# Finer first loads, squares off the first keys' path, and the token norm moved behind the first queries

## What was changed

The first two key panels are loaded and split in three pieces of 2, 3 and 3 blocks, where it was two halves of 4. Block 0 of x is loaded and split in two: its first 344 columns, and the rest; TensorE takes the first column group of block 0 for both panels first. The scaling of the core's own columns (`xg`) goes from ScalarE, one small operation per block, to VectorE, one operation for all blocks at the end. ScalarE squares a block one block later, and VectorE adds the last two squares after `xg`. `norm` is a step of its own between the first queries (`qa` 0) and the first values (`v` 0), and `bc` goes behind `v` 0; so VectorE's root of the token variances moves as well. TensorE begins with 8 products of ones that nothing reads. A gap of 1352 elements in the buffers' layout keeps `qt` off the columns that are then still in use.

```diff
 C3 = T // 3
+WARM_UP = 8
...
-    s = [("kk", 0), ("qa", 0), ("bc", 0), ("v", 0), ("vt", 0), ("v", 1), ("ro", 0), ("v", 2), ("v", 3), ("ro", 1)]
+    s = [("kk", 0), ("qa", 0), ("norm", 0), ("v", 0), ("bc", 0), ("vt", 0), ("v", 1), ("ro", 0), ("v", 2), ("v", 3), ("ro", 1)]
...
-ROOTS = [step for step in SCHEDULE if step[0] in ("kk", "aN", "oN", "rN", "rsN", "hN", "fN")]
+ROOTS = [step for step in SCHEDULE if step[0] in ("norm", "aN", "oN", "rN", "rsN", "hN", "fN")]
...
+    def piece(x, b):
+        return flat(x[:, PIECES[b][0]:PIECES[b][1]])
+
+    def sp_load_piece(sp, h, b):
+        sp.dma_start(piece(raw(h), b), panel_source(h)[:, PIECES[b][0] * P:PIECES[b][1] * P]).then_inc(piece_loaded[2 * b + h], 16)
+
+    def act_high_piece(act, h, b):
+        act.wait_ge(piece_loaded[2 * b + h], 16)
+        nc.scalar.copy(piece(w_h[:, h], b), piece(raw(h), b)).then_inc(piece_high, 1)
+
+    def dve_low_piece(dve, h, b):
+        dve.wait_ge(piece_high, 2 * b + h + 1)
+        nc.vector.tensor_tensor(piece(w_l[:, SLOT[h]], b), piece(raw(h), b), piece(w_h[:, h], b).bitcast(F),
+                                ALU.subtract).then_inc(piece_low, 1)
...
+                for group in ((0,), (1, 2)) if k == 0 else ((0, 1, 2),):
+                    for h in range(2):
+                        if group[0] == 0 and k == 0:
+                            take_wide(pe, ("ka", h))
+                        panel = w_h[:, h], w_l[:, SLOT[h]]
+                        for j, (part_w, part) in enumerate(((0, 0), (0, 1), (1, 0))):
+                            for b, (first, _) in enumerate(PIECES):
+                                if k == first and group[0] == 0 and part == 0:
+                                    pe.wait_ge(piece_low if part_w else piece_high, 2 * b + h + 1)
+                            if h == 0 and part_w == 0:
+                                pe.wait_ge((x_high, x_split)[part], k + 2 if k else 1 + (group[0] > 0))
+                            for c in group:
+                                last = pe.matmul(wide_thirds(("ka", h))[:, c, :], panel[part_w][:, k, :],
+                                                 x_hl[:, k, part, c * C3:(c + 1) * C3], start=k == 0 and j == 0,
+                                                 stop=k == KD - 1 and j == 2)
+                        if k == KD - 1:
+                            last.then_inc(wide_full, 1)
+            values_of_sample(0)
+
+        def warm_up():
+
+            pe.wait_ge(ones_set, 1)
+            for _ in range(WARM_UP):
+                pe.matmul(single(("vs", 0))[:, 0:P], ones[:, :], ones[:, :], start=True, stop=True)
...
-        def norm():
+        def norm(_):
...
+        warm_up()
...
         nc.scalar.activation(rstd_tok[:, :], tok_var[:, :], ACT.Sqrt)
-        act_high_half(act, 0, 0)
-        next_panel[0] = 2
-        for k in range(KD):
-            if k == 1:
-                act_high_half(act, 0, 1)
-            act.wait_ge(x_loaded[k], 16)
-            nc.scalar.activation(x_hl[:, k, 0, :], x_raw[:, k, :], ACT.Copy, scale=gain(0, k)).then_inc(x_high, 1)
-            if k < 2:
-                act_high_half(act, 1, k)
+        def high_part(k, cols):
+            nc.scalar.activation(x_hl[:, k, 0, cols], x_raw[:, k, cols], ACT.Copy, scale=gain(0, k)).then_inc(x_high, 1)
+
+        def square(k):
             if k >= 2:
                 act.wait_ge(x_summed, max(1, k - 2))
             nc.scalar.activation(x_sq[:, k % 2, :], x_raw[:, k, :], ACT.Square).then_inc(x_squared, 1)
-            last = nc.scalar.activation(xg[:, k, :], x_raw[:, k, own_cols], ACT.Copy, scale=gain(0, k))
-        last.then_inc(xg_ready, 1)
-        act.wait_ge(half_high, 4)
+
+        act_high_piece(act, 0, 0)
+        act.wait_ge(x_first, 16)
+        high_part(0, slice(0, C3))
+        act_high_piece(act, 1, 0)
+        act.wait_ge(x_loaded[0], 16)
+        high_part(0, slice(C3, T))
+        for k in range(1, KD):
+            act.wait_ge(x_loaded[k], 16)
+            high_part(k, slice(0, T))
+            if k == 1:
+                act_high_piece(act, 0, 1)
+                act_high_piece(act, 1, 1)
+            square(k - 1)
+            if k == 2:
+                act_high_piece(act, 0, 2)
+                act_high_piece(act, 1, 2)
+        square(KD - 1)
+        next_panel[0] = 2
+        act.wait_ge(piece_high, 2 * len(PIECES))
...
+        def low_part(k, cols):
+            v.scalar_tensor_tensor(x_hl[:, k, 1, cols], x_raw[:, k, cols], gain(0, k), x_hl[:, k, 0, cols].bitcast(F), ALU.mult,
+                                   ALU.subtract).then_inc(x_split, 1)
+
+        def add_squares(k):
+            dve.wait_ge(x_squared, k + 1)
+            if k >= 2:
+                dve.wait_ge(x_summed, k - 1)
+            a = x_sq[:, 0, :] if k == 1 else x_acc[:, :]
+            v.tensor_tensor(x_acc[:, :], a, x_sq[:, k % 2, :], ALU.add).then_inc(x_summed, 1)
+
+        dve_low_piece(dve, 0, 0)
+        for group, cols in enumerate((slice(0, C3), slice(C3, T))):
+            dve.wait_ge(x_high, group + 1)
+            low_part(0, cols)
+            if group == 0:
+                dve_low_piece(dve, 1, 0)
+        for k in range(1, KD):
+            dve.wait_ge(x_high, k + 2)
+            low_part(k, slice(0, T))
+            if k < 3:
+                dve_low_piece(dve, 0, k)
+                dve_low_piece(dve, 1, k)
+            if k < KD - 1 and k >= 2:
+                add_squares(k - 1)
+        for k in range(KD):
+            dve.wait_ge(x_loaded[k], 16)
+        v.tensor_tensor(xg[:, :, :], x_raw[:, :, own_cols], con["gains"][:, 0:KD].unsqueeze(2).to_broadcast([P, KD, NO]),
+                        ALU.mult).then_inc(xg_ready, 1)
+        add_squares(KD - 2)
+        add_squares(KD - 1)
         next_panel[0] = 2
+        dve.wait_ge(piece_low, 2 * len(PIECES))
...
         sp.dma_start(con["gains"][:, :], ins["gains"]).then_inc(gains_loaded, 16)
-        sp_load_half(sp, 0, 0)
-        for k in range(KD):
+        sp_load_piece(sp, 0, 0)
+        sp.dma_start(x_raw[:, 0, 0:C3], ins["x_t"][0][:, 0:C3]).then_inc(x_first, 16)
+        sp_load_piece(sp, 1, 0)
+        sp.dma_start(x_raw[:, 0, C3:], ins["x_t"][0][:, C3:]).then_inc(x_loaded[0], 16)
+        for k in range(1, KD):
             sp.dma_start(x_raw[:, k, :], ins["x_t"][k]).then_inc(x_loaded[k], 16)
-            if k == 0:
-                sp_load_half(sp, 1, 0)
-                sp_load_half(sp, 0, 1)
-            elif k == 1:
-                sp_load_half(sp, 1, 1)
+            if k < 3:
+                sp_load_piece(sp, 0, k)
+                sp_load_piece(sp, 1, k)
```

More of the change, by code:

```diff
@@ L38 @@
 C3 = T // 3
+WARM_UP = 8
+PIECES = ((0, 2), (2, 5), (5, KD))
 PAST, PAGE, N_PHYS = 512, 128, 40
@@ L228, in psum_tables @@
         elif kind == "kk":
-            one = [("vs", 0), ("norm", 0)]
-        elif kind in ("v", "vs", "vt", "O", "saK", "vN", "saT", "saO", "oT", "kdT", "vT", "rsO", "roT", "rN", "hN", "fN"):
+            one = [("vs", 0)]
+        elif kind in ("v", "vs", "vt", "O", "saK", "vN", "saT", "saO", "oT", "kdT", "vT", "rsO", "roT", "rN", "hN", "fN", "norm"):
             one = [(kind, i)]
@@ L327, in hybrid_layer @@
                                        ("lam_in", [P, 4, DHD], F))
-    kt, v_sb, swap, s_sb, mask, qt, q_swap = stage(
+    kt, v_sb, swap, s_sb, mask, _, qt, q_swap = stage(
         ("kt", [P, 2, T], F), ("v_sb", [P, 2, NB, 2 * DV], F), ("swap", [P, T], F), ("s_sb", [P, 2, SEQ], F),
-        ("mask", [P, SEQ], F), ("qt", [P, 2, NO], F), ("q_swap", [P, NO], F))
+        ("mask", [P, SEQ], F), ("skip_q", [P, 1352], F), ("qt", [P, 2, NO], F), ("q_swap", [P, NO], F))
     rk, rt, sx = stage(("rk", [P, 2, T], F), ("rt", [P, T], F), ("sx", [P, NB, 2, RH * P + P], R))
@@ L391, in hybrid_layer @@
     raw_loaded = [sem(f"raw_loaded{s}") for s in range(SLOTS + CAST)]
-    half_loaded = [sem(f"half_loaded{j}") for j in range(4)]
-    half_high, half_low = sem("half_high"), sem("half_low")
+    piece_loaded = [sem(f"piece_loaded{j}") for j in range(2 * len(PIECES))]
+    piece_high, piece_low = sem("piece_high"), sem("piece_low")
     panel_high, panel_used = sem("panel_high"), sem("panel_used")
@@ L398, in hybrid_layer @@
     single_free = [sem(f"single_free{b}") for b in range(8)]
-    x_loaded = [sem(f"x_loaded{k}") for k in range(KD)]
+    x_first, x_loaded = sem("x_first"), [sem(f"x_loaded{k}") for k in range(KD)]
     gains_loaded, tok_ready, new_sc_ready = sem("gains_loaded"), sem("tok_ready"), sem("new_sc_ready")
@@ L597, in first_keys @@
             for k in range(KD):
-                for h in range(2):
-                    if k == 0:
[L600 to L617, removed]
@@ L1009, in final_squares @@
             pe.matmul(single(key)[:, 0:NO], ones[:, :], h_sq[:, KD - 1, :], start=False, stop=True).then_inc(single_full, 1)
-        steps = {"kk": first_keys, "ka": ka, "own": lambda i: own_tile(("own", i), FIRST["own", i]),
+        warm_up()
```

(34 more changed lines are left out.)

## What the kernel has to compute

```python
def rms_norm(x, g):
    xf = x.astype(F32)
    y = xf * lax.rsqrt(jnp.mean(xf * xf, axis=-1, keepdims=True) + NORM_EPS)
    return (y * g.astype(F32)).astype(x.dtype)
...
        xn = rms_norm(hp, norm_mix_g[l])
        qa, ka, va, qr, kr, vr, gr, g_a, g_b = project_in(xn, w_in[l], pos_p)
        oa = diff_attn_prompt(qa, ka, va, lam)
        s_p, orr = retention_prompt(qr, kr, vr, log_gamma)
        hp = hp + merge_out(oa, orr, gr, g_a, g_b, b_gate[l], subln_g[l], lam_init, w_pa[l], w_pb[l], w_o[l])
        hp = hp + swiglu(rms_norm(hp, norm_ffn_g[l]), w_gu[l], w_down[l])
```

## Baseline

| what | value |
|---|---|
| device time, median of 3 runs | 751.91 us (751.55 to 753.29) |
| the profiled execution, its own time | 751.36 us |
| its span, slowest core | 749.5 us (cores: 746.8 to 749.5) |
| PE busy in the span | 728.6 us (97%) |
| DVE, ACT busy in the span | 295.8 us, 174.8 us |
| PE busy in 0:5, 5:10, 10:15, 15:20 us | 0.00, 0.69, 4.93, 4.41 us |
| DMA in the same stretches | 106, 170, 356, 310 GB/s |
| PE busy in 20:45, 45:50, 50:60 us | 25.00, 4.62, 10.00 us |
| PE busy in 60:150, 150:250, 250:400, 400:550, 550:700 us | 89.76, 99.53, 148.54, 150.00, 149.78 us |
| the first landing of a piece of `in_x_t` that ScalarE waits for | it starts on it at 8.01 us |
| products of the last block of panel 0 end, of the whole step | 34.1 us, 39.8 us |
| `bc` on PE; tables scaled on DVE; first key's turn begins on DVE | 42.03 to 44.3 us; 45.44 to 47.8 us; 49.62 us |
| first scores on PE | 58.49 us |

### One profiled run, no edit

The page is one execution under the profiler, slowest core; times in us unless marked ns, Lnnn a source line. Parts: engine busy times, 40 slices in busy tenths (PEclk is TensorE's granted clock), DMA queues, the critical chain, the costliest instruction groups (busy, mean ns, idle before and its releaser), DMA issues.

```text
span 749.5 us, 13465 instructions; the slowest of 8 cores (746.8 to 749.5 us)
## 1 busy us (share of the span) xinstructions
PE 728.6 (97%) x5752; PEld 703.3 (94%) x5752; DVE 295.8 (39%) x609; ACT 174.8 (23%) x323; POOL 66.3 (9%) x115
## 2 busy tenths in 40 slices
PE   4999999999999999999999999999999999999995
PEld 4999999989998998999999999999989999999995
DVE  4775171544517165354443457311554312111002
ACT  5733131231304032120101035552110021000111
POOL 0000000000000000120202040400000012222100
PEclk9999999999999999999999999999999999999998
DMA  8922322411241235341505164616978799998961
GB/s 230 270 102 75 135 61 83 123 57 61 57 124 61 85 96 170 113 146 52 170 30 168 54 190 151 196 58 195 333 248 249 257 305 319 324 303 283 273 217 31
DMA packets 39050, 120.96 MB, mean 161 GB/s; under 512 B 5200, under 2 KB 9296, under 8 KB 38736
## 3 DMA queue, kind: packets, MB, share of 16 engines
q1 hardware_dynamic: 37840, 115.91, 49.7%
q0 software_dynamic: 1152, 4.19, 1.8%
HBM read 116.06 MB, written 4.03 MB: 160 GB/s over the span
## 4 chain that ended last, share of the span: by engine, by line
PE 93%; DVE 2%; ACT 1%; DMA 1%; issue 1%; SPq 0%; DVEq 0%; ACTq 0%
PE psum L550 30%; PE psum L688 12%; PE psum L591 12%; PE psum L966 9%; PE psum L631 9%; PE psum L779 8%; PE psum L610 3%; PE psum L755 2%; PE psum L744 2%; DMA x_raw<-in_x_t 1%; PE psum L725 1%; PE psum L734 1%; DVE w_l L516 1%; PE psum L814 0%; ACT w_h L510 0%
## 5 line engine op out<-in xcount | busy, mean ns | idle before, releaser
L550 PE MATMUL psum<-xg,raw 128*128 128x136 f32 x768 | 94.7, 281 | 0.0
L550 PEld LDWEIGHTS psum<-xg,raw 128*128 128x128 f32 x768 | 91.8, 191 | 2.0 <-issue 1.2
L591 PE MATMUL psum<-x_hl,w_h 128*128 128x344 f32 x384 | 91.4, 322 | 1.5 <-DVEq L1368 1.5
L688 PE MATMUL psum<-w_h,x_hl 128*128 128x256 f32 x512 | 91.4, 282 | 1.1 <-DVE zg L1465 0.7
L688 PEld LDWEIGHTS psum<-w_h,x_hl 128*128 128x128 f32 x512 | 78.0, 188 | 6.6 <-issue 3.5
L688 PE MATMUL psum<-w_l,x_hl 128*128 128x256 f32 x256 | 71.5, 279 | 0.0
L516 DVE TENSOR_TENSOR w_l<-raw,w_h 128x1024 fp32r<-128x1024 f32 x30 | 37.9, 1279 | 80.9 <-ACT w_h L510 76.4
L591 PEld LDWEIGHTS psum<-x_hl,w_h 128*128 128x128 f32 x384 | 66.1, 188 | 2.3 <-DVEq L1368 2.3
L591 PE MATMUL psum<-x_hl,w_l 128*128 128x344 f32 x192 | 61.3, 319 | 0.0
L550 PE MATMUL psum<-hg,raw 128*128 128x136 f32 x448 | 54.0, 279 | 0.0
L631 PE MATMUL psum<-x_hl,w_h 128*128 128x344 f32 x288 | 53.5, 321 | 0.0
(11 more groups left out here) (281 smaller groups left out, 1047.2 us busy)
## 6 DMA issues: line engine op xcount, KB each, us to landing
raw<-in_w_gu SPq DMA_DIRECT2D x28, 512.0 KB, 7.9
raw<-in_w_gr SPq DMA_DIRECT2D x16, 512.0 KB, 4.2
raw<-in_w_gate SPq DMA_DIRECT2D x16, 512.0 KB, 4.5
raw_late<-in_w_gu SPq DMA_DIRECT2D x16, 512.0 KB, 8.9
raw<-in_w_down SPq DMA_DIRECT2D x14, 512.0 KB, 5.6
raw<-in_w_vr SPq DMA_DIRECT2D x12, 512.0 KB, 6.1
raw<-in_w_pb SPq DMA_DIRECT2D x12, 512.0 KB, 6.6
x_raw<-in_x_t SPq DMA_DIRECT2D x8, 516.0 KB, 11.5
```

The source lines that it names most:

```text
L550: last = pe.matmul(single(key)[:, 0:width], raw(n)[:, k, :], moving(k), start=k == 0, stop=k == KD - 1)
L591: last = pe.matmul(wide_thirds(key)[:, c, :], w[:, k, :], x_hl[:, k, part, c * C3:(c + 1) * C3], start=k == 0 and j == 0, stop=k == KD - 1 ...
L688: last = pe.matmul(single(key)[:, 0:2 * DV].rearrange("p (j n) -> p j n", j=2), x_hl[:, k, part, t * P:(t + 1) * P], w[:, :, k, :], start= ...
```

## On the chip

Run time stayed within half a per cent, up by 0.19%.

The changed kernel takes 753.25 us, the kernel before 751.66 us in the same comparison (22 runs each): the ratio is 1.0019 (95% interval 1.0013 to 1.0025), so it is slower by about 1.5 us.

A forecast was written before the change was run, and what follows sets the result against it. The prediction took TensorE to bound the kernel, busy 97% of the span. Its terms, 1.0 + 1.3 + 0.3 = 2.6 us off 751.9, gave 749.3 us, range 747.3 to 751.2.

The forecast's parts named there:

- TensorE bounds the kernel: Whole kernel: TensorE busy 97% of the span, nearly gapless from 60 us, so opening time reaches the end almost whole.
- The start: Opening, block 1: queue ahead falls from 1.8 to 1.3 MB, 1.4 us at 356 GB/s; 1.0 us kept.
- The products of ones: Start of TensorE: the 8 products give little, since the first blocks wait for data anyway.
- The clock behind the norm: Norm and products behind: half clock for 3.4 us costs 1.7 us; queries between mostly remove it, 1.3 us kept.
- The first values ahead of the spread: Between norm and spread: hides VectorE's root and most of the 0.4 us table-load wait; 0.3 us gained.
- the strongest way to a slower kernel: Before first scores: VectorE's chain late, TensorE waits 3 us, clock falls anyway; 753 us. Slower by over 0.2%: 0.05.

## Review

### Why the kernel became slower, and not 2.6 us faster

**The main cause.** The step that spreads the root over the partitions (`bc`) was moved behind the first values (`v` 0). It starts a chain: ScalarE copies the spread out (1.2 us), VectorE scales both tables (2.38 us), copies the own part, turns the first query, and only then empties the PSUM bank of the small value sums (`vt` 0), 5.0 us after the spread has ended. At this stage two banks alternate, and the third values (`v` 2) need that bank. With `bc` ahead of `v` 0 there are two value steps and the sums before `v` 2, and `v` 2 waited for nothing; with `bc` behind it there is one value step, and TensorE sits idle for 1.83 us, on all 8 cores (the only wait at this stage before was 0.38 us, ahead of the second values). From the sums to the first scores the cores took 11.35 us before and take 13.0 us now, 1.65 us more. The slowest core takes 14.57 us, since its clock falls to 0.50, 1.2 GHz, behind the wait.

With the spread moved alone, in the kernel before, the same wait was there on all 8 cores (1.3 to 1.4 us, at a lower clock). With the sums put behind the second values in the changed kernel, and nothing else changed, the kernel took 750.45 us instead of 753.25 us, the third values waited 0.38 us, and no core showed the half clock from 35 to 58 us. About 1.5 of these 2.8 us are the wait that every core had (15.2 us from the spread to the scores with it, 13.7 us without it). The other part isn't split by any run: the half clock costs a core 1.55 us, but in the profiled execution the slowest core without it ended only 0.2 us earlier, as its first keys ended 1 us later.

**TensorE bounds the kernel, and what the opening saves or loses reaches the end: right.** The slowest core starts the scores 1.45 us later and ends 1.4 us later; from 150 to 700 us TensorE's busy time is the same to 0.01 us in both profiles.

**The start, forecast to gain 1.0 us: mis-sized.** The load was forecast right: block 1 comes 1.48 us earlier in the mean (forecast 1.4 us). But the products of the first keys end only 0.30 us earlier in the mean, 0.08 us on the slowest core, and kernels with this same opening ended them anywhere from 34.68 to 35.42 us, around the 34.98 us of the kernel before: no gain is shown. The forecast took TensorE to be waiting for block 1, which it did before (0.59 us for its low part). In the changed kernel no core shows a wait for block 1: TensorE is at block 0 until 13.84 us in the mean (14.20 us before), 14.1 us on the slowest core, where the clock is at 0.50:

```profile
8.00:10.00 2.00, 1.23 (x3) 0.50 0.94 286
10.00:12.00 2.00, 1.87 (x5) 0.50 0.92 301
12.00:14.00 2.00, 2.00 (x9) 0.50 0.93 257
```

(windows of the changed kernel: us, TensorE busy, granted clock, DMA share, GB/s). Behind it three cores wait for blocks 2 and 3: 0.46 and 0.33 us on core 3, which was 1.29 us ahead of the kernel before at the start of block 2 and 0.08 us ahead at that of block 4. All the pieces of both panels are still loaded ahead of block 3, as before. The other five cores show no wait from block 1 on. With the last pieces moved behind block 3 its low part came 0.85 us earlier and the first keys ended only 0.2 us earlier, within the scatter, so how much the landing still holds up is open. With nearly the old order of the steps and the new loading the kernel took 752.07 us, a ratio of 1.0003 to the kernel before.

**The products of ones, forecast to give little: right.** Without them 753.4 us instead of 753.25 us.

**The clock behind the norm, forecast to gain 1.3 us: right in mechanism, and about right in size.** In the kernel before, the sums and the norm keep the array nearly empty for 3.0 us, and four of 8 cores show the half clock behind them; from the norm to the spread these took 6.9 to 7.0 us, the other four 5.35 us. With the queries between the two no core shows it. That is 1.6 us on each core that had it, the slowest among them, and 0.8 us in the mean. With the norm ahead of the queries again, and the new loading kept, four of 8 cores showed it again. The Trainium skill, in "TensorE: Matmul & The Clock Gate", section "What's actually happening", says that "the default state is throttled, and activity releases the throttle"; the trace agrees, with the clock at half up to 14 us, behind thin products and behind idle time. The forecast missed that this hangs on the core: the fall has to be counted over all 8 cores, not read off the slowest.

**The first values ahead of the spread, forecast to gain 0.3 us: this is the step that failed.** It was counted as hiding VectorE's root and the 0.4 us wait for the table load. The root cost nothing before either: TensorE was busy for all of 20 to 45 us. The 0.38 us were a wait for ScalarE's copy of the first values, and ScalarE had itself been idle for 0.48 us before that copy, until TensorE was done with them (47.40 us); the table load was over at 46.7 us. This wait did go, and a longer one came. The other end of the chain was checked against the first scores alone, as the strongest way to a slower kernel, with 753 us. The chain was the right one, but its first deadline was the bank of the sums, needed 2.9 us after them, and not the scores: with the first key turned at 55.7 us, TensorE came to the scores at 59.94 us and didn't wait there. The clock did not fall "anyway after the norm" either, but behind the new wait. That the 753 us of this rival came true is luck: it had 3 us of wait at the scores, and there was none.

**The sum.** On the slowest core of the profiled executions: 0.1 us from the start, 1.7 us up to the sums from the norm's side, and then a loss of 3.2 us (14.57 us instead of 11.35 us): 1.45 us slower at the scores.

### What to carry to other kernels

When a step moves, look for all consumers of what it starts, the release of buffers above all: the first deadline of a chain can be a PSUM bank that an unrelated small step took, not the result itself. Where two banks alternate, a small product whose bank an engine empties late holds up the step after the next; put it so late that the bank is empty by the time that step comes. An earlier landing is worth something only if the engine is waiting for it, so ask first at what clock the work before it runs and when it would be done. And where the slowest of 8 cores counts, compare milestones over all cores and several executions: here the same opening ended over a range of 0.7 us in the mean.

### What the runs showed of the hardware

- Behind an idle stretch of 1.83 us the clock fell on some cores and not on others: on one of 8 in the profile of the changed kernel, on two of 8 without the products of ones, and on none with the wait filled or removed, in one profile each. So few falls don't prove that the idle time is their cause. In both profiles with it, the slowest core is one that has it. The wait and what followed it cost 2.8 us in the metric, but 2.0 us in the mean span of the eight cores (749.4 to 747.4 us with the wait removed).
- Sixteen instructions of ones (8 products, 3.44 us of work from 1.00 us on) did not leave the clock up for the block products, which start at 6.38 us: on the slowest core the granted clock was 0.68 between 7 and 8 us and 0.50 from 8 to 14 us.
- The granted clock in the rows can miss the start of a kernel. In the kernel before it reads 1.00 from 10 to 14 us on the slowest core, yet three products of 344 columns took 0.86 us there, from 11.57 us to the next at 12.43 us, and 0.47 us from 20.76 to 21.23 us. The Trainium skill, in "TensorE: Matmul & The Clock Gate", section "Seeing it yourself", warns that the clock's trace events have been observed to be unreliable and asks for a cross-check; these durations are a check of another kind, and they bear the warning out:

```profile
11.57 1.06 PE L610 MATMUL psum<-x_hl,w_l 128*128 128x344 f32 x3
...
20.76 0.63 PE L610 MATMUL psum<-x_hl,w_l 128*128 128x344 f32 x3
```
